# Moving the first convolution taps to ScalarE, regrouping the solve's levels and dropping filler in a two-layer hybrid trunk

## The diff under test

Six things change together. (1) The 14 filler products after the first piece of every down projection are gone. (2) In the first feed-forward's down projection ScalarE splits pieces between the three table activations. (3) ScalarE makes the first tap of both convolutions, VectorE the other three, and the splits of the S5 input's unit may come one tap earlier. (4) TensorE runs the retention queries' unit before it waits for the second convolution. (5) In each level of the solve the two head halves come one after the other, each with its half of the gate's unit behind its first product, and `SIDE` has the order to match. (6) Products that spread one row over partitions read 32 rows instead of 128, and two unused strips of 16 and 32 columns are put before `xh` and `xl`.

```diff
--- before.py
+++ after.py
@@ -154,8 +154,7 @@
          ("ktr", "dve"), ("vtr", "dve")]
         + [(n, "dve") for n in ("gb0", "gb1", "kk0", "bb0", "kk1", "bb1", "qk0", "qk1")]
         + [u for lv in range(LEVELS) for u in
-           ([(f"t0_{lv}", "act"), (f"t1_{lv}", "act")]
-            + [(f"{n}{hp}_{lv}", "dve") for hp in range(2) for n in LEVEL_UNITS[lv]]
+           ([u for hp in range(2) for u in [(f"t{hp}_{lv}", "act")] + [(f"{n}{hp}_{lv}", "dve") for n in LEVEL_UNITS[lv]]]
             + [(f"pq{s}", "dve") for s in ([2 * lv, 2 * lv + 1] if lv < 4 else [])]
             + ([("rotq", "dve"), ("rotk", "dve")] if lv == 4 else []))]
         + [("u", "act"), ("w", "act"),
@@ -234,6 +233,7 @@
         whi, wlo = sb("whi", SLOTS * SLOT, F32R), sb("wlo", SLOTS * SLOT, F32R)
         cst = sb("cst", NCST)
         par = sb("par", NPAR)
+        sb("before_xh", 16)
         xh = two("xh", KD, dt=F32R)
         wide = sb("wide", 32 * SEQ)[:].rearrange("p (k t) -> p k t", k=32)
         hh = two("hh", MF, dt=F32R, over="wide")
@@ -252,6 +252,7 @@
         flat8 = two("flat8", 8)
         brh = sb("brh", 8 * SEQ, F32R, over="flat8")[:].rearrange("p (n k t) -> p n k t", n=NB, k=2)
 
+        sb("before_xl", 32)
         xl = two("xl", KD, dt=F32R)
         big = sb("big", 24 * SEQ)
         hl = two("hl", MF, dt=F32R, over="big")
@@ -570,8 +571,6 @@
                             if (j, o, n) == (3, 1, 2):
                                 sum_of_first(which_after)
                             name = f"{unit}.{3 * o + n}"
-                            if (j, o, n) == (0, 0, 1):
-                                keep_busy(14)
                             wh, wl = piece(name)
                             for m in range(k0, k1):
                                 if j == 0 and o == 0:
@@ -599,6 +598,7 @@
 
             pe.wait_ge(S("par"), 16)
             pe.wait_ge(once["tables_load"], 16)
+            pair("rq")
             pe.wait_ge(S("lru_conv"), 1)
             xc = tmpA
             for unit, wname in (("lr", "wa"), ("li", "wi")):
@@ -606,7 +606,6 @@
                 for t in range(2):
                     last = mm(ps[:, t * SEQ:(t + 1) * SEQ], par_(wname, t * P, (t + 1) * P), xc[:, t, :], start=True, stop=True)
                 last.then_inc(S("side"), 1)
-            pair("rq")
             pair("rk")
 
             for unit, q0, ev in (("l2q", 0, 1), ("l2k", 2, 2)):
@@ -641,7 +640,7 @@
             for t in range(2):
                 for hp in range(2):
                     h = 2 * t + hp
-                    last = mm(ps[64 * hp:64 * hp + 64, t * SEQ:(t + 1) * SEQ], ident[:, h:h + 1].to_broadcast([P, 64]), rows, start=True, stop=True)
+                    last = mm(ps[64 * hp:64 * hp + 64, t * SEQ:(t + 1) * SEQ], ident[0:32, h:h + 1].to_broadcast([32, 64]), rows[0:32], start=True, stop=True)
             last.then_inc(S("side"), 1)
             gate(0)
             pe.wait_ge(S("k_normed"), 1)
@@ -656,7 +655,7 @@
                 ps = side_bank(unit)
                 for t in range(2):
                     h = 2 * t + hp
-                    last = mm(ps[:, t * SEQ:(t + 1) * SEQ], ident[:, row + h:row + h + 1].to_broadcast([P, P]), rows, start=True, stop=True)
+                    last = mm(ps[:, t * SEQ:(t + 1) * SEQ], ident[row:row + 32, row + h:row + h + 1].to_broadcast([32, P]), rows[row:row + 32], start=True, stop=True)
                 last.then_inc(S("side"), 1)
 
             def against_k(unit, q0, hp):
@@ -717,8 +716,7 @@
                         else:
                             last = mm(ps[:, i * P:(i + 1) * P], lowc[:, hp, t, j, :], mx[:, hp, t, j, :], start=True, stop=True)
                     last.then_inc(S("side"), 1)
-                gate(4 + lv)
-                for hp in range(2):
+                    half(f"g{4 + lv}", hp)
                     if lv:
                         pe.wait_ge(S("side_act"), side.taken(f"t{hp}_{lv}"))
                     if lv > 1:
@@ -965,10 +963,13 @@
             A(sm["sn"], sm["r1"], ACT.Sin)
             A(sm["cs"], sm["r2"], ACT.Sin).then_inc(S("psin"), 1)
             silus(1, range(4, MF))
+            split_to(piece_at("dn1_0.2") + 1)
             act.wait_ge(S("turns"), 1)
             A(sinE, turns_b, ACT.Sin, scale=SIN_SCALE).then_inc(S("tables"), 1)
+            split_to(piece_at("dn1_0.4") + 1)
             act.wait_ge(S("tables"), 1)
             A(turns_b, turns_b, ACT.Abs).then_inc(S("tables"), 1)
+            split_to(piece_at("dn1_0.5") + 1)
             act.wait_ge(S("tables"), 2)
             A(cosE, turns_b, ACT.Sin, scale=-SIN_SCALE, bias=quarter_col).then_inc(S("tables"), 1)
             squares(0)
@@ -986,10 +987,18 @@
             split_to(piece_at("qkv2.0") + 1)
             A(tmpF[:, 1, :], tmpF[:, 0, :], ACT.Ln, bias=1.0).then_inc(S("ln1p"), 1)
             A(tmpB[:, 1, :], tmpB[:, 0, :], ACT.Tanh, scale=0.5).then_inc(S("ln1p"), 1)
+            def first_taps(i):
+                act.wait_ge(S("main_act"), main.taken(f"qkv{i}"))
+                for t in (2 * i, 2 * i + 1):
+                    last = A(qkv[:, t, :], qkvp[:, t, 0:SEQ], ACT.Identity, scale=par_("gconv", t, t + 1))
+                last.then_inc(S("taps"), 1)
+
             for i in range(3):
                 ahead(f"qkv{i}")
                 act.wait_ge(S("main"), main.ready(f"qkv{i}"))
                 A(qkvp[:, 2 * i:2 * i + 2, 3:], halves(main.bank(f"qkv{i}")[:]), ACT.Identity).then_inc(S("main_act"), 1)
+                if i:
+                    first_taps(i - 1)
             act.wait_ge(S("gc"), 1)
 
             A(tmpF[:, 0, :], tmpC[:, 0, :], ACT.Exp)
@@ -1003,7 +1012,12 @@
                 act.wait_ge(S("main"), main.ready(unit))
                 A(dst, halves(main.bank(unit)[:]), ACT.Identity).then_inc(S("main_act"), 1)
 
+            first_taps(2)
             copied("lx", lxp[:, :, 3:])
+            act.wait_ge(S("main_act"), main.taken("lx"))
+            for t in range(2):
+                last = A(tmpA[:, t, :], lxp[:, t, 0:SEQ], ACT.Identity, scale=par_("lconv", t, t + 1), bias=par_("lcb", t, t + 1))
+            last.then_inc(S("taps"), 1)
             copied("ly", ly)
             copied("su", su)
 
@@ -1070,6 +1084,7 @@
                 for hp in range(2):
                     act.wait_ge(S("side"), side.ready(f"t{hp}_{lv}"))
                     A(flat(mt if lv else mx)[:, hp, :], side.bank(f"t{hp}_{lv}")[:], ACT.Identity).then_inc(S("side_act"), 1)
+                    split_to(last_piece(f"g{4 + lv}") + 2 + hp)
                 gate(4 + lv)
             gate(10)
             act.wait_ge(S("s5gin"), 1)
@@ -1429,30 +1444,26 @@
             ahead("lx")
 
             gw = lambda k, t: par_("gconv", 6 * k + t, 6 * k + t + 1)
-            for k in range(4):
+            for k in range(1, 4):
                 for t in range(6):
-                    if k == 0:
-                        if t % 2 == 0:
-                            dve.wait_ge(S("main_act"), main.taken(f"qkv{t // 2}"))
-                        last = V.tensor_scalar(qkv[:, t, :], qkvp[:, t, 0:SEQ], gw(0, t), None, ALU.mult)
-                    else:
-                        last = V.scalar_tensor_tensor(qkv[:, t, :], qkvp[:, t, k:k + SEQ], gw(k, t), qkv[:, t, :], ALU.mult, ALU.add)
+                    if k == 1 and t % 2 == 0:
+                        dve.wait_ge(S("taps"), t // 2 + 1)
+                    last = V.scalar_tensor_tensor(qkv[:, t, :], qkvp[:, t, k:k + SEQ], gw(k, t), qkv[:, t, :], ALU.mult, ALU.add)
                 if k < 3:
                     link(last)
                 if k == 1:
                     ahead("ly")
+                if k == 2:
+                    ahead("su")
             last.then_inc(S("conv"), 1)
             ahead("su")
 
             xc = tmpA
-            dve.wait_ge(S("main_act"), main.taken("lx"))
+            dve.wait_ge(S("taps"), 4)
             lw = lambda k, t: par_("lconv", 2 * k + t, 2 * k + t + 1)
-            for k in range(4):
+            for k in range(1, 4):
                 for t in range(2):
-                    if k == 0:
-                        last = V.tensor_scalar(xc[:, t, :], lxp[:, t, 0:SEQ], lw(0, t), par_("lcb", t, t + 1), ALU.mult, ALU.add)
-                    else:
-                        last = V.scalar_tensor_tensor(xc[:, t, :], lxp[:, t, k:k + SEQ], lw(k, t), xc[:, t, :], ALU.mult, ALU.add)
+                    last = V.scalar_tensor_tensor(xc[:, t, :], lxp[:, t, k:k + SEQ], lw(k, t), xc[:, t, :], ALU.mult, ALU.add)
                 if k < 3:
                     link(last)
             last.then_inc(S("lru_conv"), 1)
@@ -1573,8 +1584,8 @@
             dve.wait_ge(S("tables"), 2)
             ahead("g3")
             for lv in range(LEVELS):
-                ahead(f"g{4 + lv}")
                 for hp in range(2):
+                    split_to(last_piece(f"g{4 + lv}") + 2 + hp)
                     for n in LEVEL_UNITS[lv]:
                         m = mx if n == "xt" else my
                         unit = f"{n}{hp}_{lv}"
```

## The program it belongs to

```python
for l in range(DEPTH):   # 2
    x = x + 0.5 * swiglu(rms_norm(x, ffn1_norm[l]), ...)      # silu(x@w_gate)*(x@w_up) @ w_down
    x = x + hybrid_mixer(rms_norm(x, mix_norm[l]), ...)
    x = x + 0.5 * swiglu(rms_norm(x, ffn2_norm[l]), ...)
# hybrid_mixer
proj = hn @ w_in                                              # 1024 -> 6920 columns
out_a = gated_deltanet(...)   # silu(causal_dwconv(qkv, 4 taps)), l2norm of q and k, chunked delta rule
#   sol = triangular_solve(lower, rhs) per chunk of 64        # done here by six levels of doubling
out_b = s5_layer(...)         # 8 tiles of complex states, a scan over the tokens
out_c = rg_lru_block(...)     # causal_dwconv(xb, 4 taps) + bias, two gates, a scan
out_d = retention(...)        # rotary q and k
merged = sum(sigmoid(gate_logits) * (branches @ w_branch)); return merged @ w_out
```

## The kernel as it stood

| | |
|---|---|
| time, median of 3 runs | 1408.02 us (1407.67 to 1409.34) |
| the profiled execution | 1406.48 us, span 1404.4 us |
| granted TensorE clock, mean | 0.994 |
| busy: TensorE, VectorE, ScalarE, GpSimd | 1349.3, 928.1, 645.9, 352.5 us |
| the chain that ended last, by engine | TensorE 76%, VectorE 14%, ScalarE 4%, issue 2%, GpSimd 2%, DMA 1% |

### Its profile

How to read it: one execution, slowest core, us unless ns; L and a number is a source line. 1 busy time by engine, 2 the same in 40 slices (tenths; PEclk the granted TensorE clock), 3 DMA queues, 4 the chain that set the end, 5 groups by cost and what they waited for, 6 DMA issues and landing times.

```text
span 1404.4 us, 26420 instructions
## 1 busy us (share of the span) xinstructions
PE 1349.3 (96%) x11214; PEld 1317.5 (94%) x11214; DVE 928.1 (66%) x1339; ACT 645.9 (46%) x926; POOL 352.5 (25%) x235
## 2 busy tenths in 40 slices
PE   6999999999999999999999999989989999999998
PEld 6999999888898999999999999989888999999997
DVE  7777446886976855554477765578778677655544
ACT  6444546553234454443464454457332354544432
POOL 2000014355743720000110000235468254100000
PEclk9999999999999999999999999999999999999999
DMA  6555564443232545665555555455422335555553
GB/s 232 185 194 190 168 196 136 136 135 121 61 106 75 181 150 187 194 189 193 186 163 182 184 171 180 156 165 153 131 86 83 104 121 167 161 193 188 175 168 123
DMA packets 61316, 220.17 MB, mean 157 GB/s; under 512 B 6928, under 2 KB 7184, under 8 KB 60688
## 3 DMA queue, kind: packets, MB, share of 16 engines
q1 hardware_dynamic: 61200, 218.50, 48.6%
HBM read 217.42 MB, written 1.05 MB: 156 GB/s over the span
## 4 chain that ended last, share of the span: by engine, by line
PE 76%; DVE 14%; ACT 4%; issue 2%; POOL 2%; DMA 1%; SPq 0%; DVEq 0%; ACTq 0%; POOLq 0%
PE bank L479 23%; PE bank L481 22%; PE bank L480 22%; PE bank L731 2%; DVE wlo L1221 2%; ACT whi L893 1%; DVE qkv L1439 1%; PE bank L499 1%; PE bank L718 1%; DVE tmpA L1455 1%; DVE flat L1241 1%; POOL wlo L1130 1%; DMA raw<-weights 1%; DVE qkv L1437 1%; POOL big L1185 0%
## 5 line engine op out<-in xcount | busy, mean ns | idle before, releaser
L479 PE MATMUL bank<-xh,whi 128*128 128x256 f32 x2384 | 679.6, 285 | 11.4 <-DVE wlo L1221 7.8
L481 PE MATMUL bank<-xh,wlo 128*128 128x256 f32 x2384 | 665.3, 279 | 0.0
L480 PE MATMUL bank<-xl,whi 128*128 128x256 f32 x2384 | 664.7, 279 | 0.0
L1221 DVE TENSOR_TENSOR wlo<-raw,whi 128x1024 fp32r<-128x1024 f32 (+1 forms) x346 | 436.3, 1293 | 168.8 <-ACT whi L893 167.0
L893 ACT ACTIVATE whi<-raw 128x1024 fp32r<-128x1024 f32 (+1 forms) x414 | 415.3, 1036 | 121.4 <-DMA raw<-weights 89.7
L479 PEld LDWEIGHTS bank<-xh,whi 128*128 128x128 f32 x2384 | 449.6, 189 | 17.8 <-issue 8.8
L480 PEld LDWEIGHTS bank<-xl,whi 128*128 128x128 f32 x2384 | 450.6, 189 | 0.3
L481 PEld LDWEIGHTS bank<-xh,wlo 128*128 128x128 f32 x2384 | 450.3, 189 | 0.0
L1130 POOL TENSOR_TENSOR wlo<-raw,whi 128x1024 fp32r<-128x1024 f32 x68 | 172.8, 2553 | 197.2 <-ACT whi L893 197.1
L1171 POOL TENSOR_TENSOR flat<-flat 128x256 f32<-128x256 f32 x36 | 33.6, 933 | 729.7 <-ACT flat L912 728.7
L479 PE MATMUL bank<-hh,whi 128*128 128x256 f32 x704 | 198.9, 283 | 1.5 <-DVE wlo L1221 1.5
(11 more groups left out here) (347 smaller groups left out, 1420.4 us busy)
## 6 DMA issues: line engine op xcount, KB each, us to landing
raw<-weights SPq DMA_DIRECT2D x350, 512.0 KB, 4.0
raw<-weights SPq DMA_DIRECT2D x64, 448.0 KB, 3.9
cst<-consts SPq DMA_DIRECT2D x1, 1088.0 KB, 11.4
par<-params SPq DMA_DIRECT2D x1, 1072.5 KB, 7.7
par<-params SPq DMA_DIRECT2D x1, 1060.5 KB, 9.3
x<-x_in SPq DMA_DIRECT2D x1, 1024.0 KB, 5.4
y_out<-ret SPq DMA_DIRECT2D x4, 256.0 KB, 2.2
ropec<-positions SPq DMA_DIRECT2D x1, 128.0 KB, 2.1
```

The costliest lines, as they stand in the source:

```text
L479: mm(out, w[0], a[0], start=start, stop=False)
L480: mm(out, w[0], a[1], start=False, stop=False)
L481: return mm(out, w[1], a[0], start=False, stop=stop)
L1221: V.tensor_tensor(slot(wlo, i), slot(raw, i), r32(slot(whi, i)), ALU.subtract).then_inc(S("low_dve"), 1)
```

## On the chip

The edit hardly moved the run time (-0.46%).

The changed kernel took 1401.3 us (median of 6 runs, 1398.4 to 1404.29) against 1408.05 us before (6 runs, 1406.42 to 1409.34). The ratio is 0.9954, interval [0.9939, 0.9969]: faster by 6.7 us, a third of what was forecast.

What follows compares the result with a forecast made beforehand. TensorE was taken to set the pace, so only its filler or waits could pay. Terms of 6.2, 5.8, 7 and 3 us summed to 22 us off 1408, 1386 us; it predicted 1387 us, range 1377 to 1400.

Steps and rivals of the forecast that it cites:

- The filler: Down projections: without filler products, with splits between sine tables, 6.2 us gained in the second feed-forward, 5.8 us in the first.
- Thirty-two rows stream the same columns: nothing.: Products that spread one row over partitions: reading 32 rows instead of 128 was priced at no change.
- The retention queries cover the 0.65 us wait: Second convolution: the unit covers TensorE's wait, gates' products come 5.7 us later, mostly paid by VectorE's head start.
- the slower case that the forecast named: Mixer and down projections: gates delay key normalisation 5.7 us a layer, levels wait longer, splits run dry: 1413 us; slower 0.06.
- The first taps: Convolutions: eight taps moved to ScalarE recover most of 4.1 us lost; with the retention queries, 3.5 us a layer, 7 us.
- The levels: Solve: the new order saves 0.4 us of the 1.4 us wait for scans in each of eight places, 3 us.
- The paddings: Two unused strips before `xh` and `xl`: nothing that the trace shows.

## Afterwards

### Why the prediction was wrong

The forecast was 1387 us, 21 us faster; the kernel took 1401.3. Its direction and its largest gain held. Two parts that it priced as a gain or as nothing cost 5 to 7 us each, and these are the main cause of the miss: with the 128-row products back the kernel took 1395.1 us, and with the retention queries' unit back in its place too 1390.0. That this comes near the forecast is in part luck, as the filler gave more than its term and the convolution taps almost nothing of theirs.

**The filler, right in kind and under-sized.** The forecast took 12.0 us for the four down projections: 3.1 us of filler each, 0.7 us of stall behind the sine tables, less 0.9 us of a new wait. The traces show 14.7 us: the stretch from a down projection's first product to the next norm fell from 68.84, 67.81, 68.84 and 67.82 us to 64.51, 64.50, 65.05 and 64.51. In the kernel with only these two parts changed it is 64.68 to 64.70 us, so the filler is worth its 3.1 us and the stall 1.0 us, not 0.7. No new wait came: between the sine tables ScalarE now rounds a piece or two of the weights (1.89 us between the first two tables), and TensorE is busy 4.00 of 4.00 us where it lost 0.7. With the filler gone and the splits between the tables, and nothing else changed, the kernel took 1396.3 us, faster than the whole change at 1401.3. This is the main cause of the gain that was measured; what follows took part of it back.

**"Thirty-two rows stream the same columns: nothing." This step failed, and it was the largest.** The term is the products that spread one row (of the delta rule's gates or betas) over the partitions, which now read 32 rows. The products themselves do cost the same: 1.12 us for a pair after, 1.13 before. But behind them the clock fell. From 301 to 305 us and from 312 to 319 us the granted clock was 0.60 and 0.51 while TensorE was busy 4.00 of 4.00 and 7.00 of 7.00 us; the kernel before stands at 1.00 in the 4 and 7 us behind the same instructions, though TensorE had waited longer ahead of the first of them there, 1.42 us against 1.23 (stretch, length, busy of PE PEld DVE ACT POOL, PEclk, DMA share, GB/s):

```profile
303.00:307.00 4.00, 4.00 (x34) 3.92 (x33) 4.00 (x11) 1.36 (x3) 3.35 (x1) 1.00 0.40 114
314.00:321.00 7.00, 7.00 (x62) 6.75 (x61) 3.99 (x6) 1.54 (x2) 0.28 (x1) 1.00 0.36 117
```

With 128 rows again and all else kept, those stretches are at 1.00, the solve is 3.41 and 3.49 us a layer shorter, and the kernel took 1395.1 us instead of 1401.3. The other traces agree: of the twelve places with spreads of gates and betas in the three traces with 32 rows ten have a half-clock stretch at them or right behind, of the twenty in the five traces with 128 rows one. The spread ahead of the transposes of k, which the change cut to 32 rows as well, has none in any trace. So do whole runs: the mean clock was 0.983 to 0.989 in all 22 with 32 rows, and 0.990 to 0.995 in all 16 of changed kernels with 128 rows but one, at 0.986. The two levels are those that the Trainium skill's page "TensorE: Matmul & The Clock Gate", under "What's actually happening", gives, 1.2 and 2.4 GHz, and this case's rows agree: products follow each other every 0.21 us in the slow stretches and every 0.12 us outside. Such stretches also follow plain waits, and the one exception with 128 rows stands behind a 2.1 us wait; 128 rows do not rule them out. Why fewer rows bring the clock down no run shows.

**"The retention queries cover the 0.65 us wait": failed, with the wrong sign.** The unit of the retention queries was put ahead of the products that wait for VectorE's second convolution (the gates' products of the RG-LRU, L607). The forecast took its products as ready to hide that wait, and did not look at where VectorE makes that unit's own low part. It comes right behind that convolution. TensorE and VectorE of the kernel after (start, length, engine, line, out<-in, [idle before <- releaser]):

```profile
259.48 0.55 PE L480 MATMUL bank<-xh,whi 128*128 128x256 f32 x1 [4.56 <-DVE wlo L1236]
...
267.33 1.89 PE L607 MATMUL bank<-tmpA,par 128*128 128x256 f32 x8
```

```profile
248.85 4.61 DVE L1451 SCALAR_TENSOR_TENSOR qkv<-qkvp,par,qkv 128x256 f32<-128x256 f32 x6
253.38 4.82 DVE L1466 SCALAR_TENSOR_TENSOR tmpA<-lxp,par,tmpA 128x256 f32<-128x256 f32 x6
258.12 1.22 DVE L1236 TENSOR_TENSOR wlo<-raw,whi 128x1024 fp32r<-128x1024 f32 x1
```

The low part ends at 259.34 us, 1.1 us after the convolution. So the unit moved TensorE's wait to a later event: 4.56 us, where the gates' products, put first again, waited 3.23. The unit then ran mostly at half clock (7.85 us from 259.48 to 267.33 at a granted 0.70, against 48 records x 0.117 = 5.6, which the forecast wrote as 5.7). The gates' products, counted from the mixer's norm, came 8.1 us later than in the kernel before (263.96 less 212.25, and 267.33 less 207.56), while the second convolution ended 0.9 us earlier, so VectorE's head start did not pay for the delay. This is the first part of the slower case that the forecast named (its 1413 us is not worked out there), at 2.1 and 2.4 us a layer of longer input projections instead of 5.7. With the spreads on 128 rows again, putting the unit behind the gates' products as well took the kernel from 1395.1 to 1390.0 us.

**The first taps: the term was mis-sized.** The forecast took 3.5 us a layer from the convolution, for taps and unit, because VectorE was busy 14.89 of 15 us where TensorE lost 4.1 us, and expected most of that loss to go. It did not go: in the whole change it moved 12 us on and grew to 6.6 us (15 less 72 records x 0.117). Of the 6.6 us that the eight first taps took on VectorE, most was waiting. The taps of the kernel before (min/median/max ns), 240 to 256 us:

```profile
L1439 DVE SCALAR_TENSOR_TENSOR qkv<-qkvp,par,qkv x18: 472/478/2624, 244.3 to 254.6; 128x256 f32<-128x256 f32 x18
L1437 DVE TENSOR_SCALAR qkv<-qkvp,par x6: 337/340/2497, 240.5 to 243.9; 128x256 f32<-128x256 f32 x6
```

A first tap is 0.34 us; one of these six took 2.5 us, beside a GpSimd split of 2.50 us that began at 240.31 us. The Trainium skill's page "SBUF — State Buffer", under "SBUF: two separate sides", says that VectorE and GpSimd share a port pair as an exclusive lock, which a VectorE operation in a two-port mode or with two SBUF inputs contends for, and which is held for the whole instruction, so that the other engine blocks; the trace agrees, 2.5 us for an operation whose median is 0.34. When the first taps left, GpSimd's splits held up the next taps: in the first layer four operations of the two convolutions took 2.5 to 2.6 us before, and four took 2.6 us after (in the trace after, the 18 taps left of the first convolution have a median of 0.472 us and a longest of 2.626). So VectorE's convolutions shrank from 23.3 us (240.46 to 263.74) to 20.8 (237.30 to 258.12), not by the time that the taps had stood there. Part of this 2.5 us was lost ahead, because ScalarE makes 0.90 us of taps before the exponentials and 0.90 us behind them, and VectorE needs the exponentials and the split that follows: counted from the norm before, its convolutions began 1.5 us later. TensorE's wait changed its place and not its size: 2.64 us for a low part and 0.57 us for the second convolution before, one of 3.44 us for the second convolution with the taps on ScalarE and the rows and the unit as before. What was left was 0.4 to 0.6 us a layer in the traces, and nothing that the times show: with the taps back on VectorE as well the kernel took 1389.0 us, against 1390.0 with them on ScalarE.

**The levels: about as forecast, for little.** The forecast was 3 us from the solve's new order. With the spreads on 128 rows, the stretch from the transposes of k to the end of the solve fell from 113.10 to 112.05 and from 111.56 to 110.49 us, 2.1 us in all, the paddings' share of which is unknown. A level's period stayed at 14.6 us, because TensorE's wait went from the first S5 state to the second and kept its size: eight waits, 10.9 us against 11.2.

**The paddings (the two unused strips): "nothing that the trace shows" missed a little.** In 90 us of an up projection TensorE retires 771 or 772 records in the kernel before and in the kernel with only the filler and tables changed; the six kernels with the strips retire 773 or 774 in 22 of their 24 up projections. The first went from 129.10 to 128.73 us. The other two retire 766, at a granted clock of 1.00: the whole change in the first of its second layer, which took 127.75 us against 127.02 before, and the kernel with the spreads and the unit put back in its last. That the 774 come from the addresses is only argued, as no run moved the paddings alone; the 766 have no cause that the runs show.

Together: 14.7 us gained in the down projections, 4.5 us lost in the input projections and 4.8 us in the solve (6.9 lost to the rows, 2.1 gained by the levels), 0.6 us gained elsewhere: 6.0 us between the spans of the two traces, 1404.4 and 1398.4 us.

### What to carry to other kernels

Before work is moved into a wait, check that its own inputs do not come from behind the same event on the engine that is waited for. Price an operation that is to be moved by its median and not by its mean, for the long ones may be another engine's hold, which stays and falls on the next operation. And after any change to TensorE's products, read the granted clock of the stretch behind them, also where the products take the same time.

### What the runs showed that was not expected

The granted clock fell to half while TensorE was busy without a gap (7.00 of 7.00 us at 0.51) behind products on 32 rows, and not behind the same products on 128 rows (62 records in 7 us against 32); why is open. And products over unchanged data went 0.4% faster (774 against 771 records in 90 us) in kernels whose buffers lie 64 and 192 bytes further on; that link is open, and in two up projections of such kernels they went slower instead (766 records).
